# An eight-core two-layer hybrid transformer trunk: x loaded group by group between weight loads, three double-size weight loads, a norm interleaved with projections, and two runs of constant matmuls, all in the opening

## What was changed

1. Group 1 of x is loaded when adaLN unit 5 has landed, groups 2 and 3 when the second and the third of A's loads have landed (before: all three after adaLN unit 7).
2. In layer 0 and 1 A's six weight units of 128x1024 come as three of 128x2048 (`wina`, two projections in each). They hold three slots, so the next three units (the forget weights and two of B) are loaded behind them without waiting for the A projections.
3. In layer 0 the next group's scalings no longer follow its sum of squares in one block of eight: two are put behind each later projection, and what is left behind the last one.
4. `Warm` items, 40 and 24 matmuls of a constant 128x128 tile by itself into a PSUM bank that nothing reads: the first behind the last adaLN unit, the second behind group 0's projections.

```diff
     def a_begin(self, l):
-        return [(c, self.unit("win", l * 30 + c, 1024, c > 0)) for c in range(6)]
-
-    def a_group(self, l, pro, g, at=None, then=None):
-        for c, u in pro:
+        us = [self.unit("wina", l * 3 + i, 2048, i > 0) for i in range(3)]
+        return [(c, us[c // 2], c % 2) for c in range(6)]
+
+    def a_group(self, l, pro, g, behind=None):
+        for c, u, half in pro:
             b = 4 + self.turn("db", 4)
             bn = self.bank(b)
             key = (l, "A", 0, c, g)
             for h in range(4):
-                self.put(ProjF(key, u, g, h, b, bn) if c < 5 else ProjV(key, u, g, h, b, bn))
+                self.put(ProjF(key, u, half, g, h, b, bn) if c < 5 else ProjV(key, u, half, g, h, b, bn))
             self.put(Keep(key, l, "A", 0, 0, c, g, b, bn))
-            if c == at:
-                then()
-
+            if behind is not None:
+                for do in behind.get(c, ()):
+                    do()
+
+    def warm(self, k):
+        b = 4 + self.turn("db", 4)
+        self.put(Warm(k, b, self.bank(b)))
+
+    def norm_behind(self, nm, pool, at):
+
+        behind = {at: [lambda: self.sums(nm)]}
+        if pool:
+            self.pool_norms.add(nm[0])
+
+        def two(c):
+            for c in (c, c + 1):
+                self.put(Scale(*nm, c, "pool" if pool and c % 3 == 2 else "dve", self.tmp(), c == NCH - 1))
+        for i, c in enumerate(range(0, NCH, 2)):
+            behind.setdefault(min(at + 1 + i, 5), []).append(lambda c=c: two(c))
+        return behind
...
             if jb == 2:
                 self.sums(sq)
-            if jb == 7:
-                self.after_unit = len(self.units) - 1
-                for g in range(1, NG):
-                    self.put(LoadX(0, g, "start"))
+            if jb == 5:
+                self.put(LoadX(0, 1, ("unit", jb)))
+        self.warm(10)
         pro = self.a_begin(0)
+        self.put(LoadX(0, 2, ("unit", pro[2][1])))
+        self.put(LoadX(0, 3, ("unit", pro[4][1])))
         self.scales(sq, pool=True)
         for g in range(NG):
             if g + 1 < NG:
                 sq = self.squares("m", 0, g + 1)
-            self.a_group(0, pro, g, 3 if g == 0 else 1 if g + 1 < NG else None,
-                         lambda sq=sq: self.norm_end(sq, pool=True))
+                self.a_group(0, pro, g, self.norm_behind(sq, True, 3 if g == 0 else 1))
+                if g == 0:
+                    self.warm(6)
+            else:
+                self.a_group(0, pro, g)
...
+            elif t is Warm:
+                w.wait_ge("ones")
+                bank(it.bank, it.bn)
+                for k in range(4 * it.k):
+                    i = mm(e, PS[it.bank][:, 0:128], onesb[:, :], onesb[:, :], True, True)
+                i.then_inc(*s_warm.up(("bank", it.bank, it.bn)))
...
             if t is LoadX:
-                if it.after == "start":
-                    w.wait_ge("unit", work.after_unit)
+                if it.after[0] == "unit":
+                    w.wait_ge(*it.after)
                     e.dma_start(out=XTf[it.g], in_=x_d[it.g]).then_inc(
                         *s_x[it.g].up(*[("xt", "m", 0, it.g, c) for c in range(NCH)]))
                     continue
```

More of the change, by code:

```diff
@@ L44 @@
 Scale = namedtuple("Scale", "nn which l g c on tn last")
-ProjF = namedtuple("ProjF", "key u g h bank bn")
-ProjV = namedtuple("ProjV", "key u g q bank bn")
+ProjF = namedtuple("ProjF", "key u half g h bank bn")
+ProjV = namedtuple("ProjV", "key u half g q bank bn")
+Warm = namedtuple("Warm", "k bank bn")
 Keep = namedtuple("Keep", "key l stage s p i g bank bn")
@@ L189, in pair_proj @@
                 for h in range(4):
-                    self.put(ProjF(key, u, g, h, b, bn) if i < 2 else ProjV(key, u, g, h, b, bn))
+                    self.put(ProjF(key, u, 0, g, h, b, bn) if i < 2 else ProjV(key, u, 0, g, h, b, bn))
                     if h < 3:
@@ L545, in build @@
     win_d = din("win", [DEPTH * 30, 128, 1024])
+    wina_d = din("wina", [DEPTH * 3, 128, 2048])
     wf_d = din("wf", [DEPTH, 128, 256])
@@ L563, in build @@
     xs_d = nc.dram_tensor("xs", [NG, 128, 8 * GS], F32, kind="Internal").ap()
-    dram = {"wada": wada_d, "win": win_d, "wf": wf_d, "wmg": wmg_d, "wout": wout_d, "wfi": wfi_d, "wfo": wfo_d}
+    dram = {"wada": wada_d, "win": win_d, "wina": wina_d, "wf": wf_d, "wmg": wmg_d, "wout": wout_d, "wfi": wfi_d, "wfo": wfo_d}
     def sb(name, shape, dt):
@@ L637, in build @@
     s_ones = signal("ones")
+    s_warm = signal("warm")
     s_cond = signal("cond")
@@ L717, in tensor @@
                     bank(it.bank, it.bn)
-                wv = unit_k(it.u, 1024, 8)
+                wv = unit_k(it.u, 1024, 8, it.half * 1024)
                 for kc in (2 * it.h, 2 * it.h + 1):
@@ L1302, in _prep_shared @@
         wu.reshape(DEPTH, 8, 128, 30, 128).transpose(0, 3, 2, 1, 4).reshape(DEPTH * 30, 128, 1024))
+    sh["wina"] = np.ascontiguousarray(
+        sh["win"].reshape(DEPTH, 30, 128, 1024)[:, :6].reshape(DEPTH, 3, 2, 128, 1024).transpose(0, 1, 3, 2, 4).reshape(
+            DEPTH * 3, 128, 2048))
     wfc = np.zeros((DEPTH, 128, 8, 32), np.float32)
```

## What the kernel has to compute

```python
cond = jax.nn.silu(c)
for l in range(DEPTH):                                   # DEPTH = 2
    mod = einsum('bd,de->be', cond, w_ada[l]) + b_ada[l] # (B, 6 * 1024)
    sh_m, sc_m, g_m, sh_f, sc_f, g_f = split(mod, 6)
    h = rms_norm(x, norm_mix_g[l]) * (1 + sc_m) + sh_m
    proj = einsum('bsd,de->bse', h, w_in[l])             # A: q 512, k 128, v 128 columns, then B, C, gates
    x = x + g_m * mixer(proj, ...)
    h = rms_norm(x, norm_ffn_g[l]) * (1 + sc_f) + sh_f
    x = x + g_f * ((silu(h @ w_gate) * (h @ w_up)) @ w_ffn_out[l])
return rms_norm(x, final_norm_g)
```

## Where the time went without the edit

| what | value |
|---|---|
| time, median of 3 runs | 2605.27 us (2603.02 to 2605.75) |
| the profiled execution, span of the slowest core | 2603.9 us (cores from 2592.6 to 2603.9) |
| PE busy | 2451.3 us, 94% of the span |
| PEld busy (weight loads) | 1299.1 us, 50% |
| DVE busy | 1037.2 us, 40% |
| ACT busy | 919.1 us, 35% |
| POOL busy | 297.9 us, 11% |
| chain that ended last: PE, issue, DVE, DMA, ACT | 87%, 3%, 3%, 3%, 3% |
| mean granted TensorE clock of the cores | 0.986 to 0.994 |

### Its profile

The page is one execution under the profiler, slowest core; times in us unless marked ns, Lnnn a source line. Parts: engine busy times, 40 slices in busy tenths (PEclk is TensorE's granted clock), DMA queues, the critical chain, the costliest instruction groups (busy, mean ns, idle before and its releaser), DMA issues.

```text
span 2603.9 us, 46650 instructions; the slowest of 8 cores (2592.6 to 2603.9 us)
## 1 busy us (share of the span) xinstructions
PE 2451.3 (94%) x17636; PEld 1299.1 (50%) x17944; DVE 1037.2 (40%) x1815; ACT 919.1 (35%) x1260; POOL 297.9 (11%) x356
## 2 busy tenths in 40 slices
PE   3899999989999999999989899998999999999998
PEld 1456666654444444444435566676444444444443
DVE  1664433334445314132266434342444462322326
ACT  2466665442223410101154666645222261011012
POOL 3410010000002100000130100000000120000002
PEclk9899999999999999999999999999999999999999
DMA  9314322112224442333332111121222422222213
GB/s 206 62 17 81 59 38 64 26 25 37 37 43 122 81 81 49 66 65 65 82 122 31 18 19 27 22 64 20 37 37 37 106 73 41 41 41 38 44 25 130
DMA packets 66536, 148.37 MB, mean 57 GB/s; under 512 B 6592, under 2 KB 19456, under 8 KB 64272
## 3 DMA queue, kind: packets, MB, share of 16 engines
q0 software_dynamic: 55712, 99.76, 24.0%
q1 hardware_dynamic: 10608, 45.61, 5.0%
HBM read 228.12 MB, written 16.97 MB: 94 GB/s over the span
## 4 chain that ended last, share of the span: by engine, by line
PE 87%; issue 3%; DVE 3%; DMA 3%; ACT 3%; POOL 0%; DVEq 0%; ACTq 0%; POOLq 0%
PE ps L681 75%; PE ps L680 11%; ACT sb_PT L925 1%; DMA sb_WS<-wada 1%; DMA sb_WS<-win 1%; DVE sb_OTM L1084 1%; DVE sb_W L1021 1%; ACT sb_HT L901 0%; DVE sb_W L1019 0%; DVE sb_RCP L1078 0%; DVE sb_XT L986 0%; DVE sb_TMPF L995 0%; DMA sb_WS<-wfi 0%; DVE sb_XT L1122 0%; POOL sb_W L1158 0%
## 5 line engine op out<-in xcount | busy, mean ns | idle before, releaser
L681 PE MATMUL ps<-sb_HT,sb_WS 128*128 128x512 bf16 (+1 forms) x5631 | 1311.9, 382 | 40.8 <-DMA sb_WS<-win 11.1
L681 PEld LDWEIGHTS ps<-sb_HT,sb_WS 128*128 128x128 bf16 (+1 forms) x5760 | 553.4, 98 | 691.6 <-issue 64.4
L925 ACT ACTIVATE sb_PT<-ps 128x1024 bf16<-128x1024 f32 x392 | 395.9, 1024 | 269.8 <-PE ps L680 265.0
L681 PE MATMUL ps<-sb_W,sb_WS 128*128 128x512 bf16 x1881 | 415.4, 379 | 2.9 <-DVE sb_W L1129 0.6
L953 ACT ACTIVATE sb_TMPF<-ps 128x512 f32<-128x512 f32 x176 | 104.7, 597 | 696.2 <-PE ps L681 696.2
L1129 DVE TENSOR_TENSOR sb_W<-ps,sb_TMPF 128x512 bf16<-128x512 f32 x176 | 121.3, 691 | 484.7 <-PE ps L681 472.2
L681 PEld LDWEIGHTS ps<-sb_W,sb_WS 128*128 128x128 bf16 x1920 | 187.5, 98 | 226.7 <-issue 1.6
L680 PEld LDWEIGHTS ps<-sb_W,sb_PT 128*128 128x128 bf16 x3792 | 180.0, 97 | 148.5 <-issue 81.5
L680 PE MATMUL ps<-sb_W,sb_PT 128*128 128x65 bf16 x3792 | 212.5, 193 | 39.8 <-DVE sb_OTM L1084 16.8
L947 ACT ACTIVATE sb_TMPF<-ps 128x512 f32<-128x512 f32 x192 | 114.7, 597 | 377.0 <-PE ps L681 373.6
L1122 DVE SCALAR_TENSOR_TENSOR sb_XT<-ps,sb_modT,sb_XT 128x512 f32<-128x512 f32 x256 | 186.4, 748 | 153.9 <-PE ps L681 151.8
(11 more groups left out here) (79 smaller groups left out, 1456.0 us busy)
## 6 DMA issues: line engine op xcount, KB each, us to landing
sb_WS<-wada POOLq DMA_DIRECT2D x48, 512.0 KB, 7.9
sb_WS<-wfi POOLq DMA_DIRECT2D x44, 512.0 KB, 5.4
sb_WS<-wmg POOLq DMA_DIRECT2D x48, 384.0 KB, 4.9
sb_XT<-x SPq DMA_DIRECT2D x8, 2048.0 KB, 17.1
sb_WS<-win POOLq DMA_DIRECT2D x60, 256.0 KB, 4.4
sb_WS<-wfo POOLq DMA_DIRECT2D x24, 512.0 KB, 5.3
xs<-sb_XT SPq DMA_DIRECT2D x4, 2048.0 KB, 6.3
sb_XT<-xs SPq DMA_DIRECT2D x4, 2048.0 KB, 16.1
```

Source lines behind the costliest of these rows:

```text
L681: return e.matmul(o, lhsT=l_, rhs=r_, start=st, stop=sp)
L925: i = e.activation(out=PTF[:, pp * 1024:(pp + 1) * 1024], in_=PSA[:, base * GS:(base + 2) * GS], func=AF.Exp)
```

## Timing with the edit

Run time stayed within half a per cent, up by 0.31%.

The changed kernel takes 2613.8 us, the median of nine executions. By these the changed kernel takes 2613.6 us (2611.7 to 2615.8) and 1.0031 times the kernel before, 95% interval 1.0018 to 1.0044: about 8 us slower. That lies outside the range of the prediction and on the other side. The profiled execution took 2611.7 us, its slowest core 2610.1 us, against 2603.9 us.

A forecast was written before the change was run, and what follows sets the result against it. TensorE was taken to bound the kernel but to wait in the opening, so the change is worth what the end of that stretch moves. 14 − 4 − 5 = 5 us faster, or 2600.3 us, range 2595 to 2605.5 us.

The forecast's parts named there:

- 14 us removed: Opening: about 7 us of waits, some 3 us of half clock, and about 4 us through two scalings per projection.
- 4 us and 5 us given back: Opening: 4 us delay from x group 1 beside adaLN units 6 and 7; some 5 us from late scalings.
- The waits for weights and the half clock in group 0: A's projections, group 0: holding x back removes about 7 us of weight waits and some 3 us of half clock.
- Two scalings per projection: Group 1: removes the 2.99 us wait for a bank and the slow 15 matmuls behind it, together about 4 us.
- x group 1 beside the last two adaLN units: adaLN units 6 and 7: with 2 MB of x they need up to 12 us instead of 6; delay taken as 4 us.
- The late scalings and the 24 constant matmuls: Group starts: each next group waits about 2 us, group 1 about 4 us more than before; some 5 us in all.
- The strongest way to a slower kernel: Opening: eighth adaLN unit 6 us late, late scalings over 8 us, time 2607 us; slower by over 0.2% got chance 0.07.
- a late first A load: Opening: x group 1 takes half or more of the queues, so the first A load comes 6 us late.

## Review

### Why the prediction was wrong

The sum was 14 us removed, 4 us and 5 us given back, hence 5 us faster. Measured on the mean of the cores: 10.6 us removed, 4.9 us, 9.2 us, 0.2 us and 1.7 us given back, hence 5.4 us slower in this stretch and about 8 us in the time of the kernel.

The main cause: with the waits for weights gone, TensorE runs into the chain that makes group 1's `HT` (x group 1, its squares and sum, its scalings), and the change made that chain late. It made its start later, through the early load of x, which delays the last adaLN unit and all behind it, and its end later, through the scalings spread behind the projections. On the mean of the cores the last matmul of group 1 that waited for `HT` started at 77.8 us with the whole change, at 72.7 us with these two parts undone, and at about 77 us in the kernel before (an estimate; none waited there), though group 0 ended 5.7 us earlier than before. With the two parts undone and all else of the change kept, the stretch ended at 115.5 us against 121.6 with the whole change and 116.2 before, and the kernel took 2603.4 us against 2602.3 of before. In times over the kernel before, the whole change is at 7.8 us, with x group 1 loaded after the eighth adaLN unit it is at 4.1 us (one execution), with the scalings in one block at 4.7 us, with both at 1.1 us (two executions).

A second part of the loss is in group 1 itself. The rest of it behind that matmul took 13.8 us, and 14.6 us with both parts undone, against about 11 us in the kernel before: a 1.05 us wait for a PSUM bank, which the constant matmuls brought, and matmuls at half clock.

- *The waits for weights and the half clock in group 0, about 10 us, would go.* They went: group 0 took 10.6 us less, with the last projection at 69.14 us and full clock. The step that failed was to count them as time won. In the kernel before, group 1's `HT` was finished behind those waits. With x group 1 loaded after the eighth adaLN unit and the scalings in one block, as before, but the double weight loads and the rest of the change kept, group 0 ended 8.7 us earlier (66.7 against 75.4) and group 1 only 0.9 us earlier (87.3 against 88.2). On that kernel's slowest core group 0's last 32 matmuls ended at 66.9 us, and the last matmul of group 1 that waited for `HT` started at 72.95 us; so, on the mean of the cores, `HT` left some 4.3 us of the 8.7. Most of that went as the clock fell, here as follows: behind a stretch of single matmuls the next nine took 3.60 us and the sum 3.46 us, much of it at half clock, where 2.10 and 1.89 us are the lengths at full clock, with 1.05 us of wait for a bank between them.
- *Two scalings per projection would remove a 2.99 us bank wait and the slow 15 matmuls behind it, about 4 us.* This row stands at the start of group 2 (the prediction put it in group 1). Nothing came: that group took 16.7 us before and 16.9 after. The reading of the row was off too: on the other seven cores of the kernel before the wait at this place, 2.61 to 2.84 us, ended with `HT` and not with a bank. With the change it is split into shorter waits on `HT`, and on some cores, as here, the slow clock stayed. The changed kernel's slowest core:

```profile
92.98 1.03 PE L706 MATMUL ps<-sb_HT,sb_WS 128*128 128x512 bf16 x4
...
95.40 0.38 PE L706 MATMUL ps<-sb_HT,sb_WS 128*128 128x512 bf16 x1 [1.40 <-ACT sb_HT L932]
96.11 0.38 PE L706 MATMUL ps<-sb_HT,sb_WS 128*128 128x512 bf16 x1 [0.33 <-ACT sb_HT L932]
96.85 0.44 PE L706 MATMUL ps<-sb_HT,sb_WS 128*128 128x512 bf16 x1 [0.36 <-ACT sb_HT L932]
98.29 4.00 PE L706 MATMUL ps<-sb_HT,sb_WS 128*128 128x512 bf16 x9 [1.01 <-ACT sb_HT L932]
```

- *x group 1 beside the last two adaLN units would cost 4 us.* It cost 4.9 us: the last unit ended at 48.9 us instead of 44.0, with a wait of 8.72 us on the slowest core where there were 2.44. With x group 1 loaded after the eighth adaLN unit it ended at 42.8 us. The size was about right. The Trainium skill, "DMA: Bandwidth & Descriptors", section "Queues, rings and completion order", says that each DMA engine goes round the queues that have work, a packet at a time; the trace agrees in that both queues moved data at once, x with 33.4% of the engines' time from 30 to 50 us, while the weight queue fell from 99.4% to 70.8%.
- *The late scalings and the 24 constant matmuls would give back 5 us.* They and the uncovered chain gave back 10.9 us: 9.2 in group 1 and 1.7 in group 3. The prediction saw a wait at the start of each group, and for group 1 the six scalings behind the last projection, and put it at about 4 us more than before. It left out that group 0 would end 5.7 us earlier while group 1's sum of squares would not: it ended at 66.2 us, 3.7 us later than before. Group 1's sum of squares stands behind the fourth projection of group 0, and only 8 + 32 matmuls and the constant ones lie between it and group 1. The projections of group 1 then ran one matmul at a time from 72.63 to 79.24 us and 4.00 us more at half clock. With group 1's sum of squares moved behind the second projection that group took 17.0 us instead of 22.0, ended 3.4 us earlier (88.3 against 91.7), and the kernel took 2608.8 us. With the scalings in one block it took 20.2 us and the kernel 2608.3 us.
- *The constant matmuls.* They decide nothing: without them the kernel took 2611.1 us, 7.5 us above before, against 7.8 us with them. The first 40 do lift the clock ahead of group 0 (on the changed kernel's slowest core the granted clock was 0.50 from 50 to 52 us and 1.00 from 54 to 56), yet there `HT` comes one piece at a time, and from 58 to 62 us the clock was 0.50 again; group 1's sum of squares ended about 1 us earlier with them (66.2 against 67.3), and a 1.05 us wait for a bank, ahead of group 2's sum of squares, took it back. The 24 don't keep the clock up in group 1.

The strongest way to a slower kernel that the prediction named (the adaLN delay and late scalings, 2607 us) was near to what happened, and it was given too small a chance and too small a size. Its other part, a late first A load, did not come: with the whole change no core waited for an A load in this stretch. Three things stay open. The time of the kernel grew by 8 us, the stretch by 5.4 us on the mean of the profiled cores and 5.1 us on the latest one. Part of this is which executions were profiled: that of the changed kernel was its shortest, with 2603.9 us on the mean of its cores where the median of six is 2605.5, and that of the kernel before had 2599.0 where the median of 19 later executions is 2597.6. Where the others spent their time no trace shows. And the kernel before with the early x alone took 2609.1 us against 2602.3, though its profiled execution ended the stretch at 116.2 us, as before. Why the clock fell in group 1 in some kernels and not in others is open as well.

### What to carry to other kernels

What the removal of a wait for weights is worth depends on what the next chain leaves of it: before crediting its removal, follow when the next group's inputs are ready and subtract. When weight waits go, the producers they sheltered (squares, sum, scalings) must move earlier by as much; here the sum behind the second projection instead of the fourth shortened group 1 by 5.0 us and ended it 3.4 us earlier. A bulk load moved forward beside other loads can be paid for by a load that is on the path, as the 4.9 us of the last adaLN unit were here; look at what the queues carry in just that stretch.

### What the runs showed of the hardware

A stretch in which TensorE runs single matmuls as their data come, 0.38 us of work in each 0.7 us, was in some places followed by half clock (1.2 GHz). On the slowest core of the changed kernel nine matmuls behind seven such ones (the last two already slower, 0.59 and 0.58 us) took 4.00 us, where 2.10 us is the length at full clock (2.4 GHz), though no single wait among them was over 1.3 us; the granted clock was 0.95 from 72.6 to 77 us and 0.50 from 79.2 to 83.2 us. It is not a rule. In the kernel before with x group 1 loaded early, six cores had three to six such matmuls at this place, and on five of them the next nine took 2.10 us. Core 0 of that kernel, whose granted clock was 1.00 from 73.6 to 80 us:

```profile
76.30 0.38 PE L683 MATMUL ps<-sb_HT,sb_WS 128*128 128x512 bf16 x1 [0.33 <-ACT sb_HT L903]
76.91 0.38 PE L683 MATMUL ps<-sb_HT,sb_WS 128*128 128x512 bf16 x1 [0.24 <-ACT sb_HT L903]
78.11 2.10 PE L683 MATMUL ps<-sb_HT,sb_WS 128*128 128x512 bf16 x9 [0.82 <-ACT sb_HT L903]
```

What tells the two cases apart, no run here shows. The Trainium skill, "TensorE: Matmul & The Clock Gate", section "What's actually happening", says that the clock goes by how busy TensorE has lately been and has the two levels only; the trace agrees in that the nine matmuls ran at one of two lengths, 2.10 or about 4 us, or at a length between them where the level can have changed inside the row (3.46, 3.60 us).

An extra user of a PSUM bank in a rotating order, even one whose result nobody reads, moved a later pair of users onto the same bank. In the changed kernel and in each of its variants that kept the constant matmuls, TensorE waited 1.05 us ahead of group 2's sum of squares for the bank of the projection just before it; without the constant matmuls, and in the kernel before, there was no wait at that place.
